# A decoder step on one core: router parts fed from the unscaled residual, key weights loaded behind layer 0's experts, and the overfull experts' part moved into the experts' block

## The diff under test

- **Memory.** Ring, turned x and the lower part of the attention's arena are pieces of one tensor `arena` now, so the attention's key and value weights can be loaded into ring places that layer 0 has used up.
- **`pool_mixer`.** ACT issues the odd raw pages of the first sequence, SP the even ones. The stores of the new pooling state are issued ahead of the ten weight units. Router weights come in one load, packed on the host into 32 columns (`router_rows`).
- **`ffn_front`.** PE turns the unscaled residual. The gain of the norm is multiplied into the router weights by POOL, the row's scale into the logits by DVE. Scores are 8 matmuls of 320 token columns, in four groups of 32 output partitions; three small matmuls with a table of ones (`gather32`) add the groups up and turn them. XP's high part is made by ACT with the scale, its low part by DVE (`low_part`, the last tile's in `moe`); the gain goes into the copy of the gathered columns in `moe`. ACT issues the spill, of the unscaled x. The row sums stand behind ACT's copies of the hidden rows in layer 0, and one hidden piece (q = 16) moves behind the block.
- **`moe`.** The overfull part stands at the block's end on each engine; it scales its x by itself. In layer 0 SP asks for the three chunks of `w_kv` behind the last unit. In layer 1 SP stores each tile of the result once its sums are added; `store_result` is gone.
- **`project`.** `norm_transpose` is gone; the block turns the unscaled rows itself, two tiles ahead of the first product, and ACT's copies of the products take the row's scale. SP asks for the query weights, then the constants and gains.
- `attend_prompt` also loads the router weights of layer 1.

```diff
@@ pool_mixer
-            ahead.load_pages(sp, I, M, 0)
+            ahead.load_pages(sp, I, M, 0, range(0, NPAGE, 2), ahead.raw_in[0])
             sp.dma_start(PM, I["pool_mats"]).then_inc(mats_in, 16)
             sp.dma_start(SP[0:S, :], I["state_pool"][0].rearrange("b r d -> (b r) d")).then_inc(mats_in, 16)
             ahead.load_weights(sp, I, 1)
@@ -304,9 +324,8 @@
             sp.dma_start(pscale, I["pool_scale"][0:1, :].broadcast_to([P, D])).then_inc(scale_in, 16)
             sp.dma_start(M["C"][:, :], I["consts"]).then_inc(consts_in, 16)
             sp.dma_start(M["gT"][:, :, :], I["gainsT"]).then_inc(consts_in, 16)
-            ahead.load_pages(sp, I, M, 1)
-            for n in range(ahead.FREE):
-                load_unit(sp, I, M, 0, n)
+            sp.dma_start(router_place(M).rearrange("p k n -> p (k n)"), I["router_rows"][0]).then_inc(consts_in, 16)
+            ahead.load_pages(sp, I, M, 1, range(NPAGE), ahead.raw_in[1])
             sp.dma_start(O["new_pool_sample"][0, :, 0:STATE - STEPS, :],
                          I["state_pool"][0, :, STEPS:STATE, :]).then_inc(stored, 16)
             sp.wait_ge(xn_ready, NT)
@@ -314,11 +333,15 @@
             for b in range(NSEQ):
                 sp.dma_start(O["new_pool_sample"][0, b, STATE - STEPS:STATE, :],
                              XN[b * STEPS:(b + 1) * STEPS, 2, :]).then_inc(stored, 16)
+            for n in range(ahead.FREE):
+                load_unit(sp, I, M, 0, n)
             sp.wait_ge(stored, 16 * (2 + NSEQ))
-            sp.wait_ge(consts_in, 32)
+            sp.wait_ge(consts_in, 48)
 
         @block.scalar
         def _(act):
+            act.wait_ge(ahead.pages_in, 16)
+            ahead.load_pages(act, I, M, 0, range(1, NPAGE, 2), ahead.odd_in)
             act.wait_ge(cleared, 1)
             for n, i in enumerate((0, 2)):
                 rows = TILE_ROWS[i]
...
@@ ffn_front, ScalarE and TensorE
+                               ps[2 * i + 1][:, 0:4 * rows].rearrange("p (k t) -> p k t", k=4)).then_inc(by_act, 1)
 
             if layer == 0:
                 for m in range(2):
                     ahead.copy(nc, act, M, m, STAGE[:, 0, m])
-            copy_high(0)
-            copy_turned(0)
-            copy_high(1)
-            copy_high(2)
-            copy_turned(1)
-            copy_turned(2)
+            square_rows(0, 0)
+            square_rows(1, 2)
+            for i in range(NT):
+                copy_turned(i)
+            act.wait_ge(by_dve, NT)
+            act.wait_ge(by_act, NT)
+            act.dma_start(M["spill"], XT[:, :, :].rearrange("p k t -> p (k t)")).then_inc(spilled, 16)
+            act.wait_ge(scaled, 1)
+            act.activation(stat[:, 8:8 + NT], stat[:, 4:4 + NT], ACT.Sqrt).then_inc(rooted, 1)
+            act.wait_ge(scale_in, 1)
+            for i in range(NT):
+                copy_high(i)
             if layer == 0:
...
+            def score():
+
+                pe.wait_ge(by_dve, NT)
+                pe.wait_ge(by_act, NT)
+                pe.wait_ge(w_scaled, 1)
                 for k in range(KD):
-                    last = pe.matmul(ps[4][0:rows, 32 * i:32 * i + NG + NE], XT[:, k, i * P:i * P + rows], WR[:, k, :],
-                                     start=(k == 0), stop=(k == KD - 1))
+                    last = pe.matmul(ps[0][32 * (k % 4):32 * (k % 4) + 32, 0:TOK], WR[:, k, :], XT[:, k, :],
+                                     start=(k < 4), stop=(k >= 4))
+                last.then_inc(columns, 1)
+
+            def rows_of_logits():
+
+                pe.wait_ge(lt_ready, 1)
+                for i, rows in enumerate(TILE_ROWS):
+                    last = pe.matmul(ps[1][0:rows, 32 * i:32 * i + NG + NE], LT[:, i * P:i * P + rows], const(M, "gather32"),
+                                     start=True, stop=True)
                 last.then_inc(logits, 1)
...
@@ moe, SyncE
                 load_unit(sp, I, M, layer, n)
+            if layer == 0:
+                words = RW[:, :, :, :].rearrange("p r a n -> p (r a n)")
+                for c in range(3):
+                    at = KD * TOK + Map.WKV + c * 4096
+                    sp.wait_ge(used, UNITS * (PAIRS - 1) + max(0, (at + 4095) // (2 * D) - 3))
+                    sp.dma_start(words[:, at:at + 4096].rearrange("p (k n) -> p k n", k=KD),
+                                 I["w_kv"].rearrange("(k p) n -> p k n", p=P)[:, :, c * 512:(c + 1) * 512]).then_inc(M["kv_in"][c], 16)
...
+            def over_ended():
+                sp.wait_ge(over_done, 1)
+            over_list(sp, over_count(sp), load, load_x, over_ended)
+            if layer:
+                for i, rows in enumerate(TILE_ROWS):
+                    dst = O["y_prompt"][0, i * P:(i + 1) * P, :] if i < 2 else O["y_sample"].rearrange("b t d -> (b t) d")
+                    sp.wait_ge(added, NM * (PAIRS - 1) + 2 * i + 2)
+                    sp.dma_start(dst, H[0:rows, i, :]).then_inc(y_stored, 16)
+                sp.wait_ge(y_stored, 16 * NT)
...
@@ moe, all engines
         block = ctx.enter_context(nc.Block())
+
+        def over_count(eng):
+            eng.wait_ge(listed, 1)
+            return eng.value_load(R["over"][0:1, MAXOVER:MAXOVER + 1], min_val=0, max_val=MAXOVER)
+
+        def over_list(eng, n, body, before=None, behind=None):
+
+
+            with eng.If(n > 0):
+                if before:
+                    before()
+                with eng.Fori(0, MAXOVER) as k:
+                    with eng.If(n > k):
+                        e = eng.value_load(R["over"][0:1, bass.ds(k, 1)], min_val=0, max_val=NE - 1)
+                        body(k, e)
+                if behind:
+                    behind()
 
...
@@ project, TensorE
+            def turn_rows(i):
+                rows = TILE_ROWS[i]
+                for half in range(2):
+                    m = 2 * i + half
+                    if m >= 4:
+                        pe.wait_ge(kv_copied, m - 3)
+                        pe.wait_ge(q_copied, m - 3)
+                    for k in range(4):
+                        c = 4 * half + k
+                        last = pe.transpose(ps[4 + m % 4][:, k * rows:(k + 1) * rows],
+                                            H[0:rows, i, c * P:(c + 1) * P], ident[0:rows, 0:rows])
+                    last.then_inc(x_turned, 1)
+
+            turn_rows(0)
+            turn_rows(1)
             for i in range(NT - 1):
                 for c in orders[i]:
                     T, W, at, w = chunks[c]
                     n = i * NC + c
+                    if n == 1:
+                        turn_rows(2)
+                    if c == 0:
+                        pe.wait_ge(kv_copied, 2 * i + 2)
+                    if i == 0 and c == 3:
+                        pe.wait_ge(kv_copied, 2 * NT)
+                        pe.wait_ge(q_copied, 2 * NT)
                     if i == 0 and c < NC - 1:
                         pe.wait_ge(weights_in[c], 16)
                     if n >= 8:
```

More of the change, by code:

```diff
@@ L105 @@
     CHUNKS = 34384
+    UPPER = 34384
     GIVEN = 44640
-    WO = 33664
+    WO = 34384
     PTC = HEADS
@@ L474, in weight_ring @@
 def weight_ring(nc, M, layer):
[L477 to L481 removed]
+    M["ring"] = piece(M, 0, P, RING, 2, D)
+    M["unit_in"] = [new_sem(nc, M, f"ffn{layer}_unit_landed{n}") for n in range(RING)]
+    M["unit_used"] = new_sem(nc, M, f"ffn{layer}_unit_used")
+    yield
+    del M["ring"]
 def load_unit(sp, I, M, layer, n):
@@ L720, in _, with low_part @@
             dve.wait_ge(ranks, 2)
-            st.add(V.tensor_copy(R["total"][0:1, :], ps[4][0:1, P:P + NE]))
+            dve.wait_ge(low, 2)
+            st.add(V.tensor_copy(R["total"][0:1, :], ps[3][0:1, 0:NE]))
+def low_part(nc, dve, M, R, high, i, done):
+    H, XP, stat, rows = M["H"], R["xp"], M["stat"], TILE_ROWS[i]
+    if high is not None:
+        dve.wait_ge(high, i + 1)
+    dst = XP[0:rows, 1, i, :] if i < NT - 1 else XP[NEWTOK:P, 0, i, :]
+    nc.vector.scalar_tensor_tensor(dst, H[0:rows, i, :], stat[0:rows, 12 + i:13 + i], XP[0:rows, 0, i, :].bitcast(F32),
+                                   ALU.mult, ALU.subtract).then_inc(done, 1)
 def router_tables(R):
@@ L1025, in _, with over_expert @@
                 down_high(p)
+            def over_expert(k, e):
+                for f in range(NF):
+                    act.wait_ge(o_pair, k * NF + (f + 1))
+                    act.activation(SO[:, f, :], ps[2 * f][:, 0:TOK], ACT.Silu).then_inc(o_silu, 1)
+            over_list(act, over_count(act), over_expert)
         @block.vector
@@ L1404, in _ @@
                             src = bank[r, at:at + dst.shape[1]]
-                        nc.scalar.copy(dst, src).then_inc(copied if last else parts, 1)
+                        act.activation(dst, src, ACT.Copy, scale=stat[r, 12 + i:13 + i]).then_inc(copied if last else parts, 1)
                 if heads_from[i] == NC:
```

469 lines of the change are left out of this document (209 added, 260 removed).

## What the kernel has to compute

```python
def trunk(...):                       # shortened
    h = x
    # layer 0: causal pooling mixer, then experts
    xn = rms_norm(h, norm_mix[0]); h = h + pool_mix(ext, n_prev, pool_w[0], pool_scale[0])
    h = h + hmoe(rms_norm(h, norm_ffn[0]), router_group[0], router_expert[0], w_gate_up[0], w_down[0])
    # layer 1: shared keys and values from h, sparse attention, then experts
    ctx = build_shared_kv(h, pos, kv_past, win_prev, kv_norm, w_kv, k_norm, cmp_pe, cmp_w1, cmp_b1, cmp_w2)
    h = h + nsa_mix(rms_norm(h, norm_mix[1]), pos, ctx, w_qg[0], q_norm, w_o[0])
    h = h + hmoe(rms_norm(h, norm_ffn[1]), router_group[1], router_expert[1], w_gate_up[1], w_down[1])

def hmoe(xn, r_group, r_expert, w_gu, w_down):
    # softmax over 4 groups, take the best; softmax over its 4 experts, take the best two
    for e in range(16):
        gu = x2 @ w_gu[e]; hdn = silu(gu[:, :512]) * gu[:, 512:]
        y = y + comb[:, e:e + 1] * (hdn @ w_down[e])
```

## The kernel as it stood

| | |
|---|---|
| median of 3 runs | 1103.32 us (1102.24 to 1104.89) |
| the profiled execution | 1101.55 us |
| its span, first to last instruction | 1099.7 us |
| PE, PE weight load | 979.4 us (89%), 537.5 us (49%) |
| DVE, ACT, POOL | 345.0 us (31%), 268.4 us (24%), 30.0 us (3%) |
| moved by DMA | 288.53 MB, mean 262 GB/s |
| mean granted TensorE clock | 0.931 |

### Its profile

The page is one execution under the profiler, slowest core; times in us unless marked ns, Lnnn a source line. Parts: engine busy times, 40 slices in busy tenths (PEclk is TensorE's granted clock), DMA queues, the critical chain, the costliest instruction groups (busy, mean ns, idle before and its releaser), DMA issues. The chain is left out here.

```text
span 1099.7 us, 14759 instructions
## 1 busy us (share of the span) xinstructions
PE 979.4 (89%) x5628; PEld 537.5 (49%) x5629; DVE 345.0 (31%) x960; ACT 268.4 (24%) x594; POOL 30.0 (3%) x81
## 2 busy tenths in 40 slices
PE   3959999999996499969999999689967999999994
PEld 3858433343332244449876778446536333333332
DVE  2324022212223304450344442456526022312222
ACT  1120211121111101230366562256422211111110
POOL 0010000000000000030000000000002000000000
PEclk9978999999999599976999996699996999999998
DMA  9962899999991934258648633030018999999993
GB/s 331 402 206 96 329 409 409 410 409 408 409 409 66 347 124 201 118 131 264 205 141 269 224 126 108 2 152 2 1 52 337 409 409 409 409 409 409 409 409 127
DMA packets 98329, 288.53 MB, mean 262 GB/s; under 512 B 16384, under 2 KB 21632, under 8 KB 97223
## 3 DMA queue, kind: packets, MB, share of 16 engines
q1 hardware_dynamic: 98255, 287.53, 69.4%
HBM read 280.49 MB, written 15.50 MB: 269 GB/s over the span
## 5 line engine op out<-in xcount | busy, mean ns | idle before, releaser
L889 PE MATMUL bank<-weight_ring,moe_gatheredT 128*64 128x512 f32 x1024 | 240.6, 601 | 0.7 <-DMA weight_ring<-in_w_gate_up 0.7
L889 PEld LDWEIGHTS bank<-weight_ring,moe_gatheredT 128*64 128x64 f32 x1024 | 65.9, 136 | 130.3 <-issue 127.2
L930 PE MATMUL bank<-weight_ring,moe_hiddenT 128*64 128x512 f32 x512 | 113.6, 595 | 1.2 <-DMA weight_ring<-in_w_down 1.2
L1063 DVE TENSOR_TENSOR residual<-bank,residual 128x512 f32<-128x512 f32 (+1 forms) x96 | 65.2, 688 | 57.8 <-PE bank L952 57.8
L1668 PE MATMUL bank<-arena_b 128*128 128x256 f32 x320 | 79.2, 390 | 0.7 <-DMA arena_b<-in_pages_raw 0.7
L252 PE MATMUL bank<-weight_ring 128*128 128x256 f32 x192 | 50.8, 430 | 28.5 <-DMA weight_ring<-in_pages_raw 16.6
L1041 DVE TENSOR_TENSOR moe_hidden<-moe_silu,bank 128x256 f32<-128x256 f32 x32 | 13.5, 422 | 191.7 <-ACT moe_silu L988 191.7
L952 PE MATMUL bank<-moe_down_parts,moe_scatter 128*128 128x512 f32 (+1 forms) x192 | 67.1, 439 | 4.5 <-DVE moe_down_parts L1054 4.5
L930 PEld LDWEIGHTS bank<-weight_ring,moe_hiddenT 128*64 128x64 f32 x512 | 35.5, 137 | 65.5 <-issue 65.2
L988 ACT ACTIVATE moe_silu<-bank 128x256 f32<-128x256 f32 x32 | 12.3, 383 | 219.9 <-PE bank L889 219.9
L1668 PEld LDWEIGHTS bank<-arena_b 128*128 128x128 f32 x320 | 58.5, 193 | 8.9 <-issue 1.0
(11 more groups left out here) (313 smaller groups left out, 1121.0 us busy)
## 6 DMA issues: line engine op xcount, KB each, us to landing
weight_ring<-in_w_gate_up SPq DMA_DIRECT2D x128, 1024.0 KB, 18.4
weight_ring<-in_w_down SPq DMA_DIRECT2D x64, 1024.0 KB, 18.4
arena_b<-in_pages_sel SPq DMA_DIRECT2D x64, 256.0 KB, 3.7
arena_b<-in_pages_raw SPq DMA_DIRECT2D x40, 256.0 KB, 3.0
out_new_win_sample<-in_state_win SPq DMA_DIRECT2D x1, 8064.0 KB
weight_ring<-in_pages_raw SPq DMA_DIRECT2D x24, 256.0 KB, 4.8
arena_b<-in_w_kv SPq DMA_DIRECT2D x3, 2048.0 KB, 14.9
arena_b<-in_win_keysT SPq DMA_DIRECT2D x8, 512.0 KB, 4.5
```

What stands on the lines that cost most here:

```text
L889: last = pe.matmul(ps[e % 2][g * CAP:(g + 1) * CAP, :], XS[:, k, x * CAP:(x + 1) * CAP], w[:, :, g, :], start=(k == 0), stop=(k == KD - 1))
L930: last = pe.matmul(ps[3 + half][x * CAP:(x + 1) * CAP, :], HT[:, x, c % 2, (c // 2) * CAP:(c // 2 + 1) * CAP], RW[:, (n + x) % RING, c % 2 ...
L1063: V.tensor_tensor(hv, scatter_bank(p, m)[0:rows, :], hv, ALU.add).then_inc(added, 1)
```

## Measured

Faster: a run takes 4.2% less time than it did.

The changed kernel takes **1058.45 us** (median of 4 runs, 1056.19 to 1059.89) where the kernel before took 1104.11 beside it: a ratio of 0.9583, 95% interval 0.9555 to 0.961. The forecast was 1054, in a range of 1046 to 1066. The profiled execution took 1058.02 us at a span of 1055.8, so 43.9 us of span are gone, where the terms promised 49.1. A later set of runs of both kernels (experiment 9) gave a ratio of 0.9557 (0.9531 to 0.9583).

The account below looks back on a forecast made before the run. PE, busy 89% of the span, was taken as the bound, so only gaps between its long stretches could gain. Terms summed to 49.1 us: 1101.55 to 1052.4, or 1054 beside the median, range 1046 to 1066.

Parts of the forecast that it names:

- A: Pooling part to the first router part's start: earlier pages gain 1.3 us, stores ahead of weight units bring 8.3 in all.
- Rival 3: Pooling block still ends late because SP is not done with the ten units before PE; 1060 us, chance 0.09.
- B: First router part to the first gather: copies first, faster first products and grouped score products gain 8.5 us (3.5 to 9.5).
- Rival 1: Router score products: the four 32-column groups run one after another, 4.5 us instead of 1.2; 1062 us, chance 0.06.
- C: Overfull experts' part at layer 0: two block changes vanish, gain 4.0 us (1.9 to 4.9).
- D: Attention's start: unscaled x turned at once, key and value weights loaded earlier; gain 14.8 us (10 to 16).
- Rivals 2 and 4: DVE or loads bound the projections (1063 us, chance 0.14); TensorE stays at 1.2 GHz after its early start (1150, 0.03).
- E: Second router part, to its first gather: turns start at once and logits come sooner; gain 7.0 us (4.5 to 8.2).
- the upper bound is the DMA stream: Second router part and layer 1's experts: 102 MB of loads need 250.5 us, leaving 10.3 us less some 2.
- the experts' part of layer 0 is unchanged: Layer 0's experts keep their length, each load still starting from PE's progress; no gain or loss counted.
- the clock and waits in the samples' part: Projections' clock and PE's waits in the attention's samples: forecast wrong if they moved beyond the terms' own errors.
- F: The kernel's end: first two result tiles stored while the last is added; gain 6.5 us (5 to 7.5).

Follow-up runs that it names:

- experiment 9: The changed kernel run again with no edit; 1057.97 us, ratio 0.9557 to the kernel before.
- experiment 1: The changed kernel with the ten weight units issued ahead of the pooled-state stores again, not behind them; ratio 0.9625 to the kernel before, span 1064.1 us.
- experiment 6: The changed kernel with all eight pages of the first sequence issued by SyncE, none by ScalarE; ratio 0.9545 to the kernel before, span 1054.7 us.
- experiment 8: The changed kernel with the row scales of both router parts worked out ahead of the copies of the turned rows again; 1056.24 us, ratio 0.9554.
- experiment 2: The changed kernel with the overfull experts' part in a block of its own and the result's stores in a third; 1066.04 us, ratio 0.9624.
- experiment 3: The changed kernel with key and value weights loaded at the projections' head again, not under layer 0's last experts; 1065.36 us, ratio 0.9627.
- experiment 4: The changed kernel with all 16 weight-ring places asked for at the head of layer 1's router part, instead of 5; ratio 0.9657, span 1067.2 us.
- experiment 5: The changed kernel with four layer 1 weight units loaded during the prompt's attention, seven more at the router part's head; ratio 0.9501, span 1050.8 us.
- experiment 11: The changed kernel with four layer 1 units loaded during the prompt's attention and row scales worked out ahead of the copies; 1056.0 us, ratio 0.9554.
- experiment 7: The changed kernel with SyncE waiting for the last of all sums before issuing the first store of the result; 1056.08 us, ratio 0.9553.

## Review

### Why the prediction was right, and where it was off

The time lies in the range, 4.4 us above the point. It is that near partly by luck: the gaps gave 2.0 us more than forecast, and that hides part of the 7.2 that the long stretches took back. By its steps:

- **A, 8.3 forecast, 6.9 measured.** The stores were worth what was said (7.0 of the 8.3), and experiment 1 puts 7.4 on them. The step that failed is "ACT now issues four ... the pages land near 15.3. Gain 1.3". The first product began between 16.5 and 17.4 us in all thirteen traces, with two issuing queues or one. The DMA engines were the limit and not SP's issuing: from 4 us to the first product their share was 1.04 at 375 GB/s (before 1.03 at 386), not 407 from 3 us on, and 5.4 MB had moved by then, not the 4.9 counted. SP issues the loads behind the pages sooner, the pooling matrices at 8.44 and not 12.84 as in experiment 6, so their packets are in the engines beside the pages, and a page takes over 9 us and not 5.5. Experiment 6 shows that the second queue is worth nothing in this order; no run holds the matrices back beside it. The Trainium skill ("DMA: Bandwidth & Descriptors", section "Issuing engines are not separate DMA queues") says that transfers of all issuing engines run on the same DMA engines and that a second issuer saves only issue time; here the rows agree, and by it the term would have been 7.0. Rival 3 did not come: units are issued until 49.16, PE ends the block at 57.4.
- **B, 8.5 and 8.2.** Copies of the hidden rows first, fast first products and score products each came as worked out. Two other steps were off and cancelled: the eight pieces behind the block took 15.7 us at a clock of 0.89 and not 14.1, behind 2.0 us without work, and PE got there 1.3 us sooner than summed. The other new order of this part, scales behind the copies of the turned rows, is free in layer 0 (experiment 8): hidden work covers it. Rival 1, which wanted 4.5 us for the score products, fell by their 1.28.
- **C, 4.0 and 4.65.** Right in size. But own blocks account for only 1.7 of it, or 3.3 at the first product (experiment 2). What the rest was in the kernel before, the traces do not say.
- **D, 14.8 and 15.6.** Right in size and place, measured to the end of the products; another 0.8 of the stretch's 21.1 lies behind them, most of it only where the cut falls. The forecast didn't split D; experiment 3 does: 7.6 for the load under layer 0's last experts. The clock rose with the turns, as forecast: 0.95 over the stretch, before 0.88. Rivals 2 and 4 did not come.
- **E, 7.0 and 8.1 to the gather.** Right there. The spill landed 10.9 us after its issue, 14.8 us into the part and ahead of the block's end: the engines were shared, not queued behind five units. The rule of the Trainium skill that stood beside this term ("DMA: Bandwidth & Descriptors", section "Queues, rings and completion order") agrees with this trace, and the first gather came 18.0 us in, even ahead of the 18.8 that go with its gain of 7.3.
- **The experts of layer 1: 3.2 us given back.** This is the largest miss, and I had its number: "the upper bound is the DMA stream ... leaves 10.3, less some 2 us". I used it as a ceiling on E alone. The step that failed is to leave this part at its old length. The stream is a second chain beside PE's: after the last load lands PE and DVE still have the last down products, scatters and sums (11.5 us), and the last loads are asked for only as PE frees places. The measured stream ends at 254.9, not 252.5. It got 5.9 us earlier where the start got 8.1 earlier, which is 2.2 of the 3.2, and PE's waits for units grew from 1.9 to 3.4 us. Experiments 4, 5 and 11 show it. The other 1.0 is not the stream but the last scatters' clock: from their start to the last sum 5.46 us, before 4.45.
- **The experts of layer 0: 1.1 lost,** where "the experts' part of layer 0 is unchanged". Its last 12 scatters took 4.60 and not 3.04; DVE's sums hide 0.5 of that, and from their start to the last sum it is 5.46 and not 4.44: 1.0 of the 1.1.
- **Attention: 2.9 lost,** in what the text had called its risk, the clock and waits in the samples' part. From the same instruction on it is 2.3: 329.5 us, before 327.2. No effect of the change can be told in it: the same code took from 325.1 to 330.1 us in thirteen traces, 327.7 on average, with the old 327.2 in the middle.
- **F, 6.5 and 6.9.** Right. Experiment 7 puts 2.2 on storing as the last sums are added, experiment 2 puts 7.6 on both edits, so the blocks' share is 5.4. The end of experiment 2, 11.4 us behind the last sum, is 0.7 longer than that of the kernel before, so it does not restore that kernel exactly.

### What to carry to other kernels

Closing a gap ahead of a stretch pays in full only if the stretch's second resource has as much slack as the gap is long. Work out when its last transfer can land, add the work that stands behind it, and compare that with the new end. Where the stream then sets the end, look for places free before the gap: here four units loaded in an idle phase gave 5 us, and asking for all sixteen inside the short part lost 11, because the issuing engine stood in the block. A second issuing queue brought nothing sooner here, where the DMA engines were full.

### What the runs showed of the hardware

The granted clock of equal stretches differs from run to run of nearly equal code. The last twelve scatters of a layer stand behind 2.3 us in which PE is idle. They took 3.03 to 3.05 us in both layers before and in four of the 26 ends of the thirteen traces after, 4.41 to 4.63 in the others. Layer 0, before and in the changed kernel:

```profile
347.98 3.04 PE L952 MATMUL bank<-moe_down_parts,moe_scatter 128*128 128x512 f32 x12 [2.26 <-DVE moe_down_parts L1054]
332.99 4.60 PE L985 MATMUL bank<-moe_down_parts,moe_scatter 128*128 128x512 f32 x12 [2.26 <-DVE moe_down_parts L1120]
```

The windows of the changed kernel around them (the last three columns are clock, DMA share and GB/s):

```profile
332.00:334.00 2.00, 1.01 (x4) 0.83 (x5) 1.15 (x3) 0.07 (x1) 0.00 (x0) 0.89 1.04 387
334.00:336.00 2.00, 2.00 (x6) 1.51 (x5) 1.68 (x3) 0.00 (x0) 0.00 (x0) 0.50 0.73 270
```

At 0.50, 1.2 GHz, they are slow; before, the clock was at 1.00 from 348 to 350 us, after the same idle time. Neither the merged block (experiment 2) nor loads beside them (layer 1 has none there) explains it. Whether the change makes the low level likelier, with two ends before against 26 after, stays open. The samples and the prompt's attention spread over 5 us, at mean clocks of 0.88 to 0.90 and with PE's busy time between 302.0 and 307.6 us, the rest being waits, and hid a term of 2.2 us in experiment 7 altogether.

SyncE can stand in its own issues. In experiment 4 sixteen loads of 1 MB took it 32.5 us to issue. In the changed kernel's first part one load of 0.5 MB, issued at 10.30 us behind the pages and the other weights, held it for 11.08 us, and the same load 4.23 us in experiment 6.
